# Ordering attention's steps with a build-time list scheduler, and starting group 0's units among the first guard passes

### What is the reference?

```python
h = rms_norm(x, norm_mix_pre_g[l])
proj = h @ w_in[l]
mq, mk, mv, dq, dk, dv, ga, gb = jnp.split(proj, split_at, axis=-1)
ya = moba_attention(moba_heads(mq), moba_heads(mk), moba_heads(mv), moba_slopes)
yb = diff_attention(dq[:, :, 0], dq[:, :, 1], dk[:, :, 0], dk[:, :, 1], dv, lam, diff_slopes)
yb = rms_norm(yb, diff_subln_g[l], SUBLN_EPS) * (1.0 - lam_init)
merged = (jax.nn.sigmoid(ga) * (ya @ w_branch_a[l])
          + jax.nn.sigmoid(gb) * (yb @ w_branch_b[l]))
x = x + rms_norm(merged @ w_out[l], norm_mix_post_g[l])
h = rms_norm(x, norm_ffn_pre_g[l])
f = (jax.nn.silu(h @ w_gate[l]) * (h @ w_up[l])) @ w_down[l]
x = x + rms_norm(f, norm_ffn_post_g[l])
```

### What was edited?

`first_stage` now ends after group 0's projections and its first eight guard passes. The rest of group 0's guard and gate steps go into `first_plan`, with places from -40 to -1, and group 1's q and k projections get the same places among group 0's units that later groups have. The fixed interleaving is replaced by a greedy scheduler, run while the program is built: `Model` keeps an estimated time for TensorE, the queues of ScalarE and VectorE, the three fill banks and the DMA of the maxima. Fill steps stand in queues by kind (projections, guard, gate, and one each for the others); the order within each, and that of the `qk` and `pv` steps, is kept. At each choice a queue's head is a candidate if its place is at most `EARLY` = 5 units ahead. Among candidates that can start at once by the model the one most overdue by its place goes first (a unit's step counts as exactly on time); if none can, the one that can start first. The same model assigns the banks. The instructions of each step, their operands and their number are as before.

```diff
--- before.py
+++ after.py
@@ -148,8 +148,7 @@
             plan += [((3.3 if g <= 4 else 6.3), ("yt", g - 1, 3, 0, 0))]
     if s < 8:
         qk = [st for c in range(4) for kind in "qk" for st in proj(kind, s, c)]
-        if s >= 2:
-            plan += spread(qk, 0.5, 35.5)
+        plan += spread(qk, 0.5, 35.5)
         plan += spread([st for c in range(4) for st in proj("v", s, c)], 35.6, 69.0)
         plan += spread(guard(s, 0, range(8)), 36.0, 47.0) + spread(guard(s, 0, range(8, 16)), 47.0, 71.5)
         plan += [(48.0, ("nm", s, 0, 0, 0)), (49.6, ("mt", s, 0, 0, 0))]
@@ -174,49 +173,39 @@
             if c >= 2:
                 out += early[6 * (c - 2) + 3 * (k % 4) // 2:6 * (c - 2) + 3 * (k % 4 + 1) // 2]
         out += [("fill", st) for kind in "qkv" for st in proj(kind, 0, c)]
-    rest = [st for st in guard(0, 0, range(8, 16))]
-    tail = [("ks", 0, 0, 0, 0), ("nm", 0, 0, 0, 0), ("gi", 0, 0, 2, 0), ("gi", 0, 0, 3, 0), ("mt", 0, 0, 0, 0)]
-    tail += [("gi", 0, 1, 2, 0), ("gm", 0, 0, 2, 0), ("gm", 0, 0, 3, 0), ("gi", 0, 1, 3, 0)]
-    tail += [st for c in range(2) for st in proj("qk"[c], 1, 0)]
-    nxt = [st for c in range(1, 4) for kind in "qk" for st in proj(kind, 1, c)]
-    for i, st in enumerate(rest):
-        tail.append(st)
-        if i in (5, 8):
-            tail.append(("gm", 0, 1, 2 + (i > 5), 0))
-        tail += nxt[24 * i // 28:24 * (i + 1) // 28]
-    return out + [("fill", st) for st in tail] + [("lam", 0)]
+    return out
+
+
+def first_plan():
+
+    at = [-40 + i for i in range(40)]
+    plan = [(at[0], ("ks", 0, 0, 0, 0)), (at[0], ("nm", 0, 0, 0, 0)), (at[1], ("mt", 0, 0, 0, 0))]
+    plan += [(at[2 + 3 * i], ("gi", 0, i // 2, 2 + i % 2, 0)) for i in range(4)]
+    plan += [(at[4 + 3 * i], ("gm", 0, i // 2, 2 + i % 2, 0)) for i in range(4)]
+    plan += spread(guard(0, 0, range(8, 16)), at[2], at[39])
+    return sorted(plan, key=lambda p: p[0])
 
 
 AHEAD = 2
 
 
-def sequence_order():
-
-    out = first_stage()
-    out += [("qk", u) for u in range(AHEAD)]
+def attention_order():
+
+    out = [("qk", u) for u in range(AHEAD)]
     due = []
-    for g in range(8):
-        fill = stage_plan(g + 1)
-        for i in range(72):
-            u = 72 * g + i
-            if u + AHEAD < NU:
-                out.append(("qk", u + AHEAD))
-            out.append(("pv", u))
-            out += [(kind, ch) for at, kind, ch in due if at <= u]
-            due = [d for d in due if d[0] > u]
-            if UNITS[u].last:
-                ch = UNITS[u].ch
-                due.append((u + 1, "fin", ch))
-                if g >= 4 and UNITS[u].mp == 1:
-                    due += [(u + 2, "fb", ch), (u + 4, "fc", ch)]
-                due.sort(key=lambda d: d[0])
-            while fill and fill[0][0] < i + 1:
-                out.append(("fill", fill.pop(0)[1]))
-        assert not fill
+    for u in range(NU):
+        if u + AHEAD < NU:
+            out.append(("qk", u + AHEAD))
+        out.append(("pv", u))
+        out += [(kind, ch) for at, kind, ch in due if at <= u]
+        due = [d for d in due if d[0] > u]
+        if UNITS[u].last:
+            ch = UNITS[u].ch
+            due.append((u + 1, "fin", ch))
+            if ch // 16 >= 4 and UNITS[u].mp == 1:
+                due += [(u + 2, "fb", ch), (u + 4, "fc", ch)]
+            due.sort(key=lambda d: d[0])
     return out + [(kind, ch) for _, kind, ch in due]
-
-
-ORDER = sequence_order()
 
 
 def pass_key(st):
@@ -230,41 +219,167 @@
         self.eng, self.bank, self.prev, self.number = eng, bank, prev, 0
 
 
-def number_passes():
-
-    table, count = {}, {"act": 0, "dve": 0}
-    free = {6: 0.0, 7: 0.1, 5: 9.0}
-    holder = {5: None, 6: None, 7: None}
-    pe, busy = 0.0, {"act": 0.0, "dve": 0.0}
-    for kind, what in ORDER:
+def columns(n):
+
+    return 0.006 + 0.000415 * n
+
+
+class Model:
+
+
+
+    SEM, TO_PSUM = 0.10, 0.27
+
+    def __init__(self):
+        self.order, self.table, self.count = [], {}, {"act": 0, "dve": 0}
+        self.pe, self.busy = 0.0, {"act": 0.0, "dve": 0.0}
+        self.done = {}
+        self.free, self.holder = {5: 0.0, 6: 0.0, 7: 0.0}, {5: None, 6: None, 7: None}
+
+    def needs(self, kind, what):
         if kind == "qk":
-            pe += 0.22
-            busy["act"] = max(busy["act"], pe + 0.1) + 0.6
+            u = UNITS[what]
+            out = [("exp", what - 3)] if what >= 3 else []
+            return out + ([("rows", u.g, u.mp, u.c // 4)] if u.c in (0, 4) and u.n == 0 else [])
+        if kind == "pv":
+            u = UNITS[what]
+            out = [("exp", what)] + ([("fin", u.ch - 2)] if u.first and u.ch >= 2 else [])
+            return out + ([("v", u.g, 3, 0, 0)] if what % 72 == 0 else [])
+        if kind != "fill":
+            return []
+        pk, g, a, b, pc = what
+        if pk in ("q", "k", "v"):
+            return [("qk" if pk != "v" else "pv", 72 * (g - 1) - 1)] if g >= 2 and b == 0 else []
+        if pk == "gi":
+            return [("ks", g, 0, 0, 0), ("q", g, b, 0, 0)]
+        if pk == "gm":
+            return [("gi", g, a, b, 0)]
+        if pk == "gr":
+            out = [("q", g, b // 4, 0, 0), ("k", g, b // 4, 0, 0)]
+            return out + ([("gm", g, a, 2, 0), ("gm", g, a, 3, 0)] if g < 4 and b >= 8 else [])
+        if pk == "mt":
+            return [("nm", g, a, b, 0)]
+        if pk == "yt":
+            return [("fin" if g < 4 else "fc", 16 * g + 9 + 2 * a)]
+        return []
+
+    def opens(self, kind, what):
+        return kind == "fill" and what[0] in PASS_PARTS and (PASS_PARTS[what[0]] == 1 or what[3] == 0)
+
+    def start(self, kind, what):
+
+        t = self.pe
+        for key in self.needs(kind, what):
+            if key not in self.done:
+                return None
+            t = max(t, self.done[key])
+        return max(t, min(self.free.values())) if self.opens(kind, what) else t
+
+    def after(self, eng, t, dur):
+        self.busy[eng] = max(self.busy[eng], t) + dur
+        return self.busy[eng] + self.SEM
+
+    def place(self, kind, what):
+        self.order.append((kind, what))
+        done = self.done
+        t = self.start(kind, what)
+        if kind == "qk":
+            u = UNITS[what]
+            self.pe = t + sum(columns(nq) + (columns(128) if u.last else 0) for _, _, nq in u.parts)
+            done["qk", what] = self.pe
+            done["exp", what] = self.after("act", max(self.pe + self.TO_PSUM, done.get(("pv", what - NPB), 0.0)),
+                                           0.2 + 0.00078 * u.width)
         elif kind == "pv":
-            pe += 0.2
+            u = UNITS[what]
+            tiles = sum(2 - q0 // 128 for _, q0, _ in u.parts)
+            self.pe = t + tiles * columns(65 if u.g < 4 else 129)
+            done["pv", what] = self.pe
+        elif kind == "fin":
+            dur = 0.54 if what < 64 else 0.6 if what % 16 < 8 else 1.05
+            done["fin", what] = self.after("dve", done["pv", CHUNK_END[what] - 1] + self.TO_PSUM, dur)
+        elif kind == "fb":
+            done["fb", what] = self.after("act", done["fin", what], 1.57)
+        elif kind == "fc":
+            done["fc", what] = self.after("dve", done["fb", what], 0.69)
         elif kind == "nt":
-            pe += 0.5
-        elif kind == "fin":
-            busy["dve"] = max(busy["dve"], pe + 0.1) + 0.6
-        elif kind == "fill" and what[0] in PASS_PARTS:
+            self.pe += 0.5
+        elif kind == "fill" and what[0] == "nm":
+            done[what] = self.after("dve", 0.0, 0.7)
+        elif kind == "fill":
+            pk, g, a, b, pc = what
             key = pass_key(what)
-            eng = "dve" if what[0] in EMPTIED_BY_DVE else "act"
-            if key not in table:
-                bank = min(free, key=lambda b: free[b])
-                table[key] = Pass(eng, bank, holder[bank])
-                pe = max(pe, free[bank])
-                free[bank] = 1e9
-                holder[bank] = key
-            pe += 0.43 if what[0] in ("q", "k") else 0.24
-            if PASS_PARTS[what[0]] == 1 or what[3] == PASS_PARTS[what[0]] - 1:
-                count[eng] += 1
-                table[key].number = count[eng]
-                busy[eng] = max(busy[eng], pe + 0.1) + (1.2 if what[0] in ("q", "k") else 0.65)
-                free[table[key].bank] = busy[eng] + 0.1
-    return table, count
-
-
-PASS, NPASS = number_passes()
+            eng = "dve" if pk in EMPTIED_BY_DVE else "act"
+            if self.opens(kind, what):
+                bank = min(self.free, key=lambda i: self.free[i])
+                self.table[key] = Pass(eng, bank, self.holder[bank])
+                self.holder[bank] = key
+                self.free[bank] = 1e9
+            n = self.table[key]
+            width = min(512, 128 * (b + 1) - 512 * pc) if pk == "gr" else 512
+            diagonal = columns(128) if pk == "gr" and pc == b // 4 else 0
```

(63 more changed lines are left out.)

### What does the profiler show before the change?

How to read it: one execution, slowest core, us unless ns; L and a number is a source line. 1 busy time by engine, 2 the same in 40 slices (tenths; PEclk the granted TensorE clock), 3 DMA queues, 4 the chain that set the end, 5 groups by cost and what they waited for, 6 DMA issues and landing times.

```text
span 2928.3 us, 58171 instructions; the slowest of 8 cores (2896.2 to 2928.3 us)
## 1 busy us (share of the span) xinstructions
PE 2674.1 (91%) x19130; PEld 1529.8 (52%) x19360; DVE 1524.7 (52%) x3002; ACT 1440.1 (49%) x2910; POOL 190.6 (7%) x230
## 2 busy tenths in 40 slices
PE   4799899888899999999989889989988999999998
PEld 2465566666544444444445666666664444444444
DVE  4676777677533743233226776777783347112212
ACT  5455677677622755135224566777775237111111
POOL 0000000100011011001000000001000100210100
PEclk8878999999899999999996998999999999999999
DMA  7110111301153599456411110113023428773632
GB/s 156 12 12 21 16 17 17 38 6 17 30 62 33 177 190 151 98 105 108 87 60 12 31 17 5 14 16 38 6 31 55 44 57 235 109 108 103 84 46 94
DMA packets 229000, 184.08 MB, mean 63 GB/s; under 512 B 107818, under 2 KB 198444, under 8 KB 228716
## 3 DMA queue, kind: packets, MB, share of 16 engines
q0 software_dynamic: 199712, 87.05, 24.6%
q1 hardware_dynamic: 29004, 93.29, 10.1%
HBM read 233.52 MB, written 33.55 MB: 91 GB/s over the span
## 4 chain that ended last, share of the span: by engine, by line
PE 75%; DVE 10%; issue 7%; ACT 4%; DMA 3%; DVEq 0%; SPq 0%; ACTq 0%
PE ps L764 20%; PE ps L777 10%; PE ps L680 8%; PE ps L709 8%; PE ps L642 7%; PE ps L593 6%; DVE pmax L1057 5%; PE ps L617 5%; PE ps L726 4%; PE ps L649 3%; DMA qk<-mrow 1%; DMA xin<-x 1%; ACT pbf L836 1%; DVE tst L925 1%; PE ps L596 1%
## 5 line engine op out<-in xcount | busy, mean ns | idle before, releaser
L1057 DVE TENSOR_REDUCE pmax<-ps 128x1 f32<-128x512 f32 (+3 forms) x1280 | 756.5, 608 | 321.8 <-PE ps L680 206.6
L836 ACT ACTIVATE pbf<-ps 128x512 bf16<-128x512 f32 (+1 forms) x1152 | 643.4, 573 | 355.2 <-PE ps L593 239.0
L764 PE MATMUL ps<-reg,wgu 128*128 128x512 bf16 x2756 | 608.5, 379 | 3.2
L680 PE MATMUL ps<-qk,qk 80*128 80x512 bf16 (+3 forms) x1280 | 467.5, 368 | 66.2 <-DVE pmax L1057 33.3
L593 PE MATMUL ps<-qk,qk 82*128 82x256 bf16 (+1 forms) x2304 | 472.8, 282 | 9.1 <-DMA qk<-mrow 8.8
L764 PEld LDWEIGHTS ps<-reg,wgu 128*128 128x128 bf16 x2816 | 274.5, 98 | 326.6
L617 PE MATMUL ps<-vv,pbf 128*128 128x65 bf16 (+1 forms) x4352 | 398.5, 213 | 26.6 <-ACT pbf L836 17.5
L617 PEld LDWEIGHTS ps<-vv,pbf 128*128 128x128 bf16 x4352 | 318.4, 102 | 73.8 <-issue 39.4
L1117 DVE TENSOR_TENSOR actT<-ps,sg 128x512 bf16<-128x512 f32 x176 | 121.7, 691 | 402.8 <-PE ps L764 388.4
L642 PE MATMUL ps<-reg,wsl 128*128 128x512 bf16 x928 | 289.3, 399 | 34.0 <-DVE pmax L1057 14.4
L777 PE MATMUL ps<-Wd,actT 128*128 128x512 bf16 x1380 | 303.1, 379 | 6.1 <-DVE actT L1117 4.6
(11 more groups left out here) (103 smaller groups left out, 2438.2 us busy)
## 6 DMA issues: line engine op xcount, KB each, us to landing
xin<-x SPq DMA_DIRECT2D x58, 512.0 KB, 4.6
wgu<-w_gate POOLq DMA_DIRECT2D x44, 512.0 KB, 7.1
wgu<-w_up POOLq DMA_DIRECT2D x44, 512.0 KB, 8.9
x1s<-tst SPq DMA_DIRECT2D x32, 512.0 KB, 3.2
xin<-x1s SPq DMA_DIRECT2D x32, 512.0 KB, 4.2
y<-tst SPq DMA_DIRECT2D x32, 512.0 KB, 2.9
wsl<-w_in POOLq DMA_DIRECT2D x48, 256.0 KB, 6.6
Wd<-w_down POOLq DMA_DIRECT2D x22, 512.0 KB, 10.8
```

What stands on the lines that cost most here:

```text
L680: ins = e.matmul(ps[:, bank, 0:k1 - 512 * pc], lhsT=q[0:80, b * 128:(b + 1) * 128], rhs=kx[0:80, 512 * pc:k1], start=True, stop=not diagonal)
L764: ins = e.matmul(ps[:, b0 + up, :], lhsT=wg[:, kc, w0:w0 + 128], rhs=h2T[:, kc, cs], start=(kc == 0), stop=(kc == 7))
L836: e.activation(out=PBF[us % NPB][:, 0:w], in_=ps[:, us % 3, 0:w], func=AF.Exp).then_inc(s_exp, 1)
L1057: e.tensor_reduce(out=pmax[a][:, b, pc:pc + 1], in_=ps[:, bank, 0:nk], axis=AX.X, op=ALU.max).then_inc(s_edve, 1)
```

### How long did it take before?

| what | value |
|---|---|
| median of 3 runs | 2938.29 us |
| profiled execution, its own time | 2929.88 us |
| profiled execution, span of its slowest core | 2928.3 us |
| spans of the eight cores | 2896.2 to 2928.3 us |
| TensorE matmul busy | 2674.1 us, 91% |
| VectorE busy | 1524.7 us, 52% |
| ScalarE busy | 1440.1 us, 49% |
| TensorE's share of the chain that ended last | 75% |
| mean granted TensorE clock, that core | 0.959 |

### What was expected?

TensorE was taken to bound the kernel, with gaps (busy 88 of 100 us in attention). Half of 124 us reachable idle time goes, nothing for the clock: 2938 - 62 = 2876 us, 8 chances in 10 for 2825 to 2922.

### Did it help?

Run time went down by 3.0%.

The changed kernel takes 2846.41 us (median; 2936.96 us for the kernel before beside it). The ratio is 0.9695, 95% interval 0.9641 to 0.9749: 3% faster, 90 us. The profiled execution took 2849.87 us, its slowest core 2848.3 us (2928.3 us before); it is core 2 in both.

What follows compares the result with a forecast made beforehand.

Steps and rivals of the forecast that it cites:

- the step that carries it: In attention, TensorE stands at a blocked fill pass or unit while another step could run; the change lets that step run.
- the end of the guard passes ahead of group 0: Ahead of group 0's units, VectorE sets the pace; group 0's units now fill in, counted within the 124 us.
- The term of 124 us of reachable idle time: Idle ahead of guard, qk, pv, q/k and v projection lines, both sequences: 143.6 us, 124 reachable, half (62 us) goes.
- The 19.6 us that the sum set aside: Rest of the q and k projections' 34.0 us beyond the counted 14.4: start of a sequence, before anything can be reordered.
- The clock was given 0 us: Over the whole kernel, no gain or loss counted for the clock, which could move either way by some 20 us.
- The way to the other side: Group 1's projections crowd group 0's stage, early steps delay exponentials; with new waits and more half clock, 2955 us.
- The fear that the scheduler's ignorance of the clock: At half-clock stretches in attention, steps outlast their estimates, so misplaced steps move waits; half of 124 us goes.

### Why was the prediction right, and where it was not?

The forecast was 2876 us (2825 to 2922), from 62 us of idle time removed; the kernel takes 2846.41 us, 90 us less. The direction was right, and so was the step that carries it: TensorE stood at blocked fill steps while a unit could have run. The size was short by 28 us. That it came as near as this is partly luck: the term of the sum did not behave as it was meant to, two gains were not in it, and one part of the change was credited with a gain that it doesn't have.

- **The main cause: the scheduler's order of fill steps among the units, in which a blocked one need not hold the units.** TensorE follows one list, and in the kernel before it stood at guard passes whose bank VectorE was still emptying. Its idle time ahead of the seven fill lines was 141.8 us before and 75.1 us after, and in groups 1 to 3 its idle time per sequence went from 23.4 to 9.4 us. With the scheduler placing the steps and the start of the sequence left as it was, the kernel took 2843.33 us, ratio 0.9700 (0.9675 to 0.9724), which is the whole gain. With the scheduler forbidden to take a step ahead of its place it was the same (2842.93 us, 0.9703), and with the old bank assignment nearly so (2849.11 us, 0.9741). So it is neither the look-ahead nor, but for half a per cent at most, the banks: it is where the scheduler places fill steps among the units. Within that, letting the units pass a step that isn't ready is the likely part, but the scheduler also spreads the steps more finely (of 477 in groups 1 to 3, 184 stand between a `qk` and a `pv` in the kernel without look-ahead, and none do in the kernel before), and no run takes the two apart. "TensorE: Matmul & The Clock Gate" of the Trainium skill, under "Step-by-step: what each phase is for", says that matmuls stay in program order on TensorE, and the trace agrees: in the longest wait for the rows of maxima, 7.84 us, no matmul of another step ran.

- **The prediction counted the end of the guard passes ahead of group 0 among the waits within reach, as units of group 0 now fill in there.** Wrong. That part alone, in fixed order, took 2925.95 us, ratio 1.0005 (0.9991 to 1.0018). Work only changed place: the start got about 24 us shorter and group 0 about 17 us longer on one core, and over all cores the two together went from 215.2 to 217.3 us. With the scheduler there as well, the start and group 0 take 207.4 us per sequence with the early units and 203.6 and 205.3 us without them. The guard passes ahead of group 0 did look limited by VectorE (8.5 of 10 us busy), but TensorE was itself busy for 7.9 of those 10 us, so there was little to fill.

- **The term of 124 us of reachable idle time ahead of five attention lines, half of it recovered, was sized from the wrong view.** The idle time ahead of these lines fell from 143.6 to 132.6 us only, 11 us, while the span fell by 80 us. Two things met in that 11. Ahead of the guard passes and projections 40.4 us went. Ahead of the units 29.4 us came: 28.5 us for the maxima's DMA (8.8 us before), 23.5 us for exponentials (17.5 us before) and more for VectorE's finishing of outputs. Beside the five, four smaller fill lines (the gate and the transposes of outputs and of maxima), which the sum left out without a reason, lost 26.3 us (33.9 to 7.6 us). The 19.6 us that the sum set aside as the start of a sequence was not quite that: 6.4 us of it stood behind the first unit. Idle time over the whole span fell by 33 us (254.2 to 221.6 us, span less busy time) and busy time by 47 us for the same matmuls. Busy time can fall because time at half clock counts as busy, and because matmuls overlap in the records: four of 0.21 us each on the mean stand there as 0.39 us together (at 516.27 us of the kernel after). So a short wait between two of them can show as busy time; that this is where the rest went is an inference. The Trainium skill says in "Perfetto Trace Analysis", under "Identifying the Most-Contended Engine", that the busy share of matmuls is a poor measure of headroom, as they are pipelined; here group 1 with the clock at 1.00 in both kernels went from 83.3 us (73.1 busy) to 74.9 us (71.1 busy), so a quarter of what the order gave there had stood in the busy column.

- **The prediction took its idle time from the whole of attention. The gain lies mostly in groups 1 to 3.** They took 252.5 us per sequence before and 223.5 after, 58 of the 78 us by which the mean span fell. Groups 4 to 7 went from 325.3 to 323.2 us: their waits for exponentials rose (7.2 to 10.4 us in the second sequence of one core), the maxima rows came late (there 11.6 us for four waits, 7.5 us of it in group 5, against 1.9 us for one before), and their half-clock time went from 19.8 to 35.9 us. Part of this hangs together: in the first sequence's group 5 the granted clock fell to 0.50 at 521.0 us, after 2.3 us of the 7.84 us wait, and stayed there for 10.2 us. With the merge's weight loads moved behind group 6's v projection, the waits in group 5 went to 0.5 us and none, the half-clock time of groups 4 to 7 to 29.7 us, and their length to 315.5 us. The rest of the rise stays open.

- **The clock was given 0 us. It gave back some 17 us in groups 1 to 3.** The time at half clock there fell from 35.4 to 5.5 us per sequence. A least-squares fit over the 48 lengths of groups 1, 2 and 3 of the kernel before (8 cores, 2 sequences) gives 0.31 us of length for each us at half clock; (35.4 - 5.5) x 0.31 x 2 = 18.5 us. (In the kernel after it is 0.42 us per us, which makes the difference 17 us.) The fitted lengths without half clock, 83.1, 82.9 and 75.6 us before and 74.8, 74.9 and 71.4 us after, differ by 20.5 us, 41 us for two sequences. So, as an estimate, of the 58 us some 41 are the order itself and some 17 the clock. The half-clock time there didn't come from the starved start: with the old start kept and the scheduler behind it, it was 3.8 and 3.2 us in two runs. It was 6.4 us or less in all kernels with the new order, and 28.4 us in the one with the early start and the old order. So it went with the old order, whatever the start. That the waits of the old order brought the clock down is an inference; no run changed the clock alone. "TensorE: Matmul & The Clock Gate" of the Trainium skill says under "What's actually happening" that the clock is held down by default and that activity releases it, with which the fall of both agrees (idle 23.4 to 9.4 us, half clock 35.4 to 5.5 us per sequence).

- **The way to the other side** was that group 1's projections crowd group 0's stage and that steps taken up to five units early make exponentials come later, 2955 us in all. The first didn't happen: group 0 with its start went from 215.2 to 207.4 us. The second did, in small: on the mean of the eight cores TensorE waited 16.9 us for exponentials before, 22.8 us after, and 15.3 us with the scheduler forbidden to reach ahead. It cost nothing that the time shows, as without look-ahead other waits grew in their place (for VectorE's finishing of outputs, 22.1 us against 11.3 us on one core). The fear that the scheduler's ignorance of the clock would leave half the waits was too dark for groups 1 to 3 (23.4 to 9.4 us idle per sequence) and too bright for groups 4 to 7 (39.1 to 35.2 us). Where its model did fail was a transfer: it has 3.6 us for the rows, and one took 11.4 us from its issue.

### What carries over to other kernels?

Where one list fixes the order of an engine that is 88% busy with no saturated engine behind it, let a model of the engines and buffers place the fillers, so that one whose buffer isn't free comes later, before looking for more overlap elsewhere: the placing alone gave 3% here, while moving a block of work from one stage to the next gave nothing. Count the waits of all filler lines, the small ones too, and expect part of what they lose to come back as waits of the main work. Judge the outcome by the length of a repeated stage at full clock, not by the idle time ahead of a few lines alone. A scheduler's model needs the transfers under load; the longest wait that the new order added was for a 2 KB copy behind weight loads.

### What did the runs show of the hardware?

A stretch at half clock cost less than half of its length: 0.31 us per us in groups 1 to 3 of the kernel before. Where TensorE idled less it cost more: 0.42 us per us in the kernel after, whose groups 1 and 2 took 74.6 to 75.1 us with no half clock and 79.0 to 79.4 us with 10.2 us of it. In the kernel before, group 1 shows it directly: 90.3 us at a mean granted clock of 0.87 in the first sequence, 83.3 us at 1.00 in the second. These are windows of core 2 of the kernel before:

```profile
212.50:302.80 90.30, 81.53 (x794) 55.71 (x800) 60.20 (x137) 54.78 (x101) 2.56 (x4) 0.87 0.16 25
302.80:386.20 83.40, 73.16 (x795) 50.25 (x801) 60.07 (x137) 54.77 (x101) 2.31 (x4) 1.00 0.13 15
```

The second line is group 2 of the same sequence, the same work at 1.00: 83.4 us.

In the kernel after, the issue of the small row copy on SyncE's queue took 1.96 us in front of the late rows, against a median of 0.635 us over all 128 such issues.
